# Three buffers for the overflow weights of a two-layer mixture-of-experts decoder, with fewer buffers for overflow rows and results

### Which function is being tuned?

```python
def hierarchical_moe(xn, rg_w, rg_b, re_w, re_b, w_gate, w_up, w_down):
    ...
    expert_id = g_idx[:, None] * EXPERTS_PER_GROUP + top_i      # top-2 in the token's group
    combine = jnp.sum(jax.nn.one_hot(expert_id, N_EXPERTS) * top_w[..., None], axis=1)
    out = jnp.zeros_like(t)
    for e in range(N_EXPERTS):                                  # D = 1024, F = 256
        hdn = jax.nn.silu(t @ w_gate[e]) * (t @ w_up[e])
        out = out + (hdn * combine[:, e:e + 1]) @ w_down[e]
    return out.reshape(shape)
```

### What was edited?

The overflow weights get a third buffer (a second `wov`), and the gather for block j waits for the down projection of block j-3. The gather for block 2 is issued right behind that for block 1, ahead of the first unit. The buffers of overflow rows go from five to three, those of tail results from four to two, those of overflow results from two to one; the waits follow.

```diff
-                wov = sb(st, "wov", [128, 6144], BF16)
-                xo = [sb(st, "xo%d" % i, [128, D], BF16) for i in range(5)]
+                wov = [sb(st, "wov%d" % i, [128, 6144], BF16) for i in range(2)]
+                xo = [sb(st, "xo%d" % i, [128, D], BF16) for i in range(3)]
...
-                yh = [sb(st, "yh%d" % i, [128, D // 4], F32) for i in range(4)]
-                yo = [sb(st, "yo%d" % i, [128, D], F32) for i in range(2)]
+                yh = [sb(st, "yh%d" % i, [128, D // 4], F32) for i in range(2)]
+                yo = [sb(st, "yo%d" % i, [128, D], F32) for i in range(1)]
...
-                    return arena[:, 3, :] if i % 2 == 0 else wov[:, :]
+                    return arena[:, 3, :] if i % 3 == 0 else wov[i % 3 - 1][:, :]
...
-                    pool.wait_ge(S("turn"), turn_id[("o", l, j - 5)] + 1 if j >= 5 else 0)
+                    pool.wait_ge(S("turn"), turn_id[("o", l, j - 3)] + 1 if j >= 3 else 0)
...
-                    pool.wait_ge(S("down"), unit_o[(l, j - 2)] + 1 if j >= 2 else 0)
-                    gather(w_of("o", j), o_rw[l][:, j:j + 1], wcat_d[l][:], NE * 128 - 1).then_inc(S("wo%d" % (j % 2)), 16)
+                    pool.wait_ge(S("down"), unit_o[(l, j - 3)] + 1 if j >= 3 else 0)
+                    gather(w_of("o", j), o_rw[l][:, j:j + 1], wcat_d[l][:], NE * 128 - 1).then_inc(S("wo%d" % (j % 3)), 16)
...
                     load_wo(1)
+                    load_wo(2)
...
-                            if i + 2 < J:
-                                load_wo(i + 2)
+                            if i + 3 < J:
+                                load_wo(i + 3)
                             if late:
                                 load_w(l, late, 1)
                                 late = 0
                             if seq[k - 1][0] == "m":
                                 store_tail(seq[k - 1][1])
                             pool.wait_ge(S("y67"), G0 + k + 1)
-                            scatter(ys[:], o_rx[l][:, i:i + 1], yo[g % 2][:].bitcast(I32), NSLOT - 1).then_inc(S("yo%d" % (g % 2)), 16)
+                            scatter(ys[:], o_rx[l][:, i:i + 1], yo[0][:].bitcast(I32), NSLOT - 1).then_inc(S("yo0"), 16)
...
-                        act.wait_ge(S("yh%d" % (g % 4)), 16 * (g // 4))
+                        act.wait_ge(S("yh%d" % (g % 2)), 16 * (g // 2))
...
-                        act.wait_ge(S("yo%d" % (g % 2)), 16 * (g // 2))
-                        nc.scalar.activation(out=yo[g % 2][:], in_=ps[:, 3072:4096], func=AF.Copy).then_inc(S("y67"), 1)
+                        act.wait_ge(S("yo0"), 16 * g)
+                        nc.scalar.activation(out=yo[0][:], in_=ps[:, 3072:4096], func=AF.Copy).then_inc(S("y67"), 1)
...
-                    nc.vector.memset(wov[:].bitcast(F32), 0.0).then_inc(S("table"), 1)
+                    nc.vector.memset(wov[0][:].bitcast(F32), 0.0)
+                    nc.vector.memset(wov[1][:].bitcast(F32), 0.0).then_inc(S("table"), 1)
```

More of the change, by code:

```diff
@@ L937, in w_of @@
                         return arena[:, gm(l, i) % 3, :]
-                    return arena[:, 3, :] if i % 2 == 0 else wov[:, :]
+                    return arena[:, 3, :] if i % 3 == 0 else wov[i % 3 - 1][:, :]
                 def wo_landed(j):
-                    return 16 * ((j // 2 + 1) + ((NOV[0] + 1 - j % 2) // 2 if l else 0))
+                    return 16 * ((j // 3 + 1) + ((NOV[0] + 2 - j % 3) // 3 if l else 0))
                 def wait_weights(kind, i, part):
@@ L948, in wait_weights @@
                     else:
-                        pe.wait_ge(S("wo%d" % (i % 2)), wo_landed(i))
+                        pe.wait_ge(S("wo%d" % (i % 3)), wo_landed(i))
                 def load_xh(t):
@@ L964, in store_tail @@
                     pool.wait_ge(S("y67"), unit_m[(l, i)] + 1)
-                    scatter(ys.rearrange("n (q d) -> (n q) d", q=4), r_out[:, i:i + 1], yh[g % 4][:].bitcast(I32),
-                            4 * NSLOT - 1).then_inc(S("yh%d" % (g % 4)), 16)
+                    scatter(ys.rearrange("n (q d) -> (n q) d", q=4), r_out[:, i:i + 1], yh[g % 2][:].bitcast(I32),
+                            4 * NSLOT - 1).then_inc(S("yh%d" % (g % 2)), 16)
                 def moe_sp():
@@ L991, in load_xo @@
                     g = go(l, j)
-                    pool.wait_ge(S("turn"), turn_id[("o", l, j - 5)] + 1 if j >= 5 else 0)
-                    gather(xo[g % 5][:].bitcast(U16), o_rx[l][:, j:j + 1], xs[:], NSLOT - 1).then_inc(S("xo%d" % (g % 5)), 16)
+                    pool.wait_ge(S("turn"), turn_id[("o", l, j - 3)] + 1 if j >= 3 else 0)
+                    gather(xo[g % 3][:].bitcast(U16), o_rx[l][:, j:j + 1], xs[:], NSLOT - 1).then_inc(S("xo%d" % (g % 3)), 16)
                 def load_wo(j):
-                    pool.wait_ge(S("down"), unit_o[(l, j - 2)] + 1 if j >= 2 else 0)
-                    gather(w_of("o", j), o_rw[l][:, j:j + 1], wcat_d[l][:], NE * 128 - 1).then_inc(S("wo%d" % (j % 2)), 16)
+                    pool.wait_ge(S("down"), unit_o[(l, j - 3)] + 1 if j >= 3 else 0)
+                    gather(w_of("o", j), o_rw[l][:, j:j + 1], wcat_d[l][:], NE * 128 - 1).then_inc(S("wo%d" % (j % 3)), 16)
                 def moe_pool():
@@ L1004, in moe_pool @@
                         load_xh(t)
-                    for i in range(5):
+                    for i in range(3):
                         mm = nc.gpsimd.memset(xo[i][:].bitcast(F32), 0.0)
@@ L1008, in moe_pool @@
                     pool.wait_ge(S("cleared"), l + 1)
-                    for j in range(5):
+                    for j in range(3):
                         load_xo(j)
@@ L1015, in moe_pool @@
                         for kk in (0, 1, 2, 3) if k == 0 else (k + 3,):
-                            if kk < K and seq[kk][0] == "o" and seq[kk][1] + 5 < J:
-                                load_xo(seq[kk][1] + 5)
+                            if kk < K and seq[kk][0] == "o" and seq[kk][1] + 3 < J:
+                                load_xo(seq[kk][1] + 3)
                             if kk < K and seq[kk][0] == "m" and seq[kk][1] % 4 == 0 and seq[kk][1] + 8 < NE:
@@ L1027, in moe_pool @@
                             if i + 3 < NE and i + 3 not in COPIED[l]:
-                                if k + 1 < K and seq[k + 1][0] == "o" and seq[k + 1][1] + 2 < J:
+                                if k + 1 < K and seq[k + 1][0] == "o" and seq[k + 1][1] + 3 < J:
                                     late = i + 3
@@ L1061, in XT_pe @@
                         g = go(l, i)
-                        pe.wait_ge(S("xo%d" % (g % 5)), 16 * (g // 5 + 1))
-                        turn_pe(("o", l, i), xo[g % 5])
+                        pe.wait_ge(S("xo%d" % (g % 3)), 16 * (g // 3 + 1))
+                        turn_pe(("o", l, i), xo[g % 3])
                         return
@@ L1164, in DN_act @@
                         g = gm(l, i)
-                        act.wait_ge(S("yh%d" % (g % 4)), 16 * (g // 4))
-                        nc.scalar.activation(out=yh[g % 4][:], in_=ps[:, 3072:3328], func=AF.Copy).then_inc(S("y67"), 1)
+                        act.wait_ge(S("yh%d" % (g % 2)), 16 * (g // 2))
+                        nc.scalar.activation(out=yh[g % 2][:], in_=ps[:, 3072:3328], func=AF.Copy).then_inc(S("y67"), 1)
                     else:
                         g = go(l, i)
-                        act.wait_ge(S("yo%d" % (g % 2)), 16 * (g // 2))
-                        nc.scalar.activation(out=yo[g % 2][:], in_=ps[:, 3072:4096], func=AF.Copy).then_inc(S("y67"), 1)
+                        act.wait_ge(S("yo0"), 16 * g)
+                        nc.scalar.activation(out=yo[0][:], in_=ps[:, 3072:4096], func=AF.Copy).then_inc(S("y67"), 1)
                 def moe_act():
@@ L1243, in ys_landed @@
             nm, no = NE * (l + 1), NOV[0] + (NOV[1] if l else 0)
-            return [("%s%d" % (w, p), 16 * ((n + 1 - p) // 2)) for w, n in (("ym", nm), ("yo", no)) for p in range(2)] + [
-                ("yh%d" % p, 16 * (nm // 4)) for p in range(4)]
+            return [("%s%d" % (w, p), 16 * ((n + q - 1 - p) // q)) for w, n, q in (("ym", nm, 2), ("yo", no, 1), ("yh", nm, 2)) for p in range(q)]
         def phase_stream():
```

### Where does the old version spend its time?

One profiled execution on the slowest core, in us unless ns is written; L12 is line 12 of the kernel. 1 busy time (PEld: TensorE's weight loads), 2 busy tenths in 40 slices (PEclk: granted clock), 3 DMA queues, 4 the chain that ended last, 5 costly groups with the idle time before them and its releaser, 6 DMA issues.

```text
span 1689.5 us, 34489 instructions; the slowest of 8 cores (1672.0 to 1689.7 us)
## 1 busy us (share of the span) xinstructions
PE 1216.7 (72%) x11752; PEld 953.3 (56%) x11752; DVE 823.5 (49%) x2005; ACT 686.2 (41%) x1134; POOL 685.5 (41%) x899
## 2 busy tenths in 40 slices
PE   3899899982567677675378888888627877787553
PEld 2798688862456566554245555564526666566442
DVE  1566567755122233222458789886532322222277
ACT  2454345431223233222457766766413333232353
POOL 3011323334434445333255455443354544443562
PEclk9999899985789899888589999997759999998865
DMA  9999898894679899896999965555857999999695
GB/s 160 225 165 175 138 138 113 135 174 114 141 187 249 173 227 231 184 230 196 270 141 162 156 153 119 114 100 99 175 145 185 222 236 231 229 230 241 205 320 200
DMA packets 107214, 307.98 MB, mean 182 GB/s; under 512 B 38906, under 2 KB 49554, under 8 KB 95988
## 3 DMA queue, kind: packets, MB, share of 16 engines
q0 software_dynamic: 62576, 179.88, 61.5%
q1 hardware_dynamic: 44468, 125.91, 21.8%
HBM read 566.11 MB, written 161.48 MB: 431 GB/s over the span
## 4 chain that ended last, share of the span: by engine, by line
PE 42%; DMA 25%; DVE 14%; issue 11%; ACT 4%; POOL 2%; DVEq 1%; another core or an unknown queue 0%; ACTq 0%; POOLq 0%; SPq 0%
PE psb L1092 12%; DMA sb_wov<-wcat,sb_o_rw 9%; DMA sb_arena<-wcat,sb_o_rw 8%; PE psb L734 7%; PE psb L1115 4%; PE psb L401 4%; PE psb L1451 3%; PE psb L1055 3%; PE psb L746 2%; DMA sb_y<-ys,sb_slot 2%; DMA sb_arena<-w_in 2%; PE psb L1502 2%; DMA sb_QQ<-wq 1%; PE psb L312 1%; DVE sb_rp L1629 1%
## 5 line engine op out<-in xcount | busy, mean ns | idle before, releaser
L1208 DVE TENSOR_TENSOR sb_hd<-psb,sb_sil 128x256 bf16<-128x256 f32 (+1 forms) x128 | 58.6, 458 | 451.0 <-PE psb L1092 342.7
L734 PE MATMUL psb<-sb_xnA,sb_arena 128*128 128x256 bf16 (+1 forms) x1728 | 203.5, 280 | 22.4 <-DMA sb_arena<-w_in 13.5
L734 PEld LDWEIGHTS psb<-sb_xnA,sb_arena 128*128 128x128 bf16 x1728 | 170.0, 104 | 46.2 <-issue 24.2
L1092 PE MATMUL psb<-sb_xT,sb_arena 128*128 128x160 bf16 x2048 | 158.6, 234 | 14.9 <-issue 11.6
L1092 PEld LDWEIGHTS psb<-sb_xT,sb_arena 128*128 128x128 bf16 x2048 | 142.5, 99 | 32.5 <-issue 31.4
L1156 ACT ACTIVATE sb_sil<-psb 128x256 f32<-128x256 f32 (+1 forms) x128 | 52.6, 411 | 203.2 <-PE psb L1092 190.2
L156 POOL DMA_INDIRECT sb_xo<-xs,sb_o_rx x64 | 66.4, 1037 | 162.5 <-PE psb L1055 128.0
L1092 PE MATMUL psb<-sb_xU,sb_arena 128*128 128x128 bf16 x1056 | 77.2, 241 | 72.9 <-DMA sb_arena<-wcat,sb_o_rw 71.8
L1092 PE MATMUL psb<-sb_xU,sb_wov 128*128 128x128 bf16 x992 | 74.4, 245 | 70.4 <-DMA sb_wov<-wcat,sb_o_rw 64.9
L1092 PEld LDWEIGHTS psb<-sb_xU,sb_arena 128*128 128x128 bf16 x1056 | 72.3, 109 | 85.5 <-issue 83.5
L1147 ACT ACTIVATE sb_xT<-psb 128x1024 bf16<-128x1024 bf16 x64 | 65.5, 1024 | 135.4 <-PE psb L1055 124.3
(11 more groups left out here) (224 smaller groups left out, 2758.9 us busy)
## 6 DMA issues: line engine op xcount, KB each, us to landing
wb<-wcat POOLq DMA_DIRECT2D x99, 512.0 KB, 13.4
sb_arena<-wb SPq DMA_DIRECT2D x33, 1024.0 KB
ys<-sb_ym SPq DMA_DIRECT2D x64, 512.0 KB
sb_arena<-wcat POOLq DMA_DIRECT2D x31, 1024.0 KB
sb_arena<-wb SPq DMA_DIRECT2D x33, 512.0 KB
sb_xg<-xs SPq DMA_DIRECT2D x64, 256.0 KB
sb_arena<-wcat POOLq DMA_DIRECT2D x31, 512.0 KB
sb_h<-xT POOLq DMA_DIRECT2D x8, 1024.0 KB
```

Source lines behind the costliest of these rows:

```text
L734: mm = nc.tensor.matmul(ph(bank, half, n), lhsT=wcol(j, c, part), rhs=xn[ti % 2][:, c, :n], start=(c == 0), stop=(c == NCH - 1))
L1092: mm = nc.tensor.matmul(ps[:, bank * 512 + f * n:bank * 512 + (f + 1) * n], lhsT=w_[:, col:col + 128], rhs=x_[:, c, 0:n], start=(c == 0), ...
L1208: nc.vector.tensor_tensor(out=hd[G % 2][:, :, 0:n], in0=ps[:, 1536:1536 + 2 * n].rearrange("p (f x) -> p f x", f=2), in1=sil[G % 2][:, :, ...
```

### How long did it take before?

| | |
|---|---|
| runs, us | 1692.79, 1702.08, 1725.21 |
| profiled execution, us | 1691.46, span of its slowest core 1689.7 |
| spans of the 8 cores, us | 1672.0 to 1689.7 |
| busy share of the span | PE 72%, DVE 49%, ACT 41%, POOL 41% |
| GpSimd's queue (software_dynamic) | 179.88 MB, 61.5% of 16 engines' span |
| SP's queue (hardware_dynamic) | 125.91 MB, 21.8% |
| chain that ended last | PE 42%, DMA 25%, DVE 14%, issue 11% |
| of it, gathers of overflow weights | into `wov` 9%, into the arena 8% |

### Did it help?

New time over old: 1.0523, so slower.

The changed kernel takes 1800.26 us (median of 4 runs, 1777.79 to 1815.44) against 1709.51 us for the kernel before (4 runs, 1692.79 to 1725.21). The ratio is 1.0523, with a 95% interval of 1.0442 to 1.0605: slower. The profiled execution took 1777.79 us, against 1691.46 us before.

A forecast was written before the change was run, and what follows sets the result against it. The prediction took transfers to set the pace in the two expert stages, with the DMA engines busy. Savings of 10, 3 and 5 us made 18 us off 1702 us, giving 1684 us, range 1655 to 1722.

The forecast's parts named there:

- The wait for the store will grow, but mostly while PE would have waited for weights anyway, since one gather is still queued then.: At eviction into the single result buffer: the wait, 5.2 us in 6 times before, grows mostly during PE's waits for weights.
- The store sits behind the gather for block j+3, and a gather took 14.42 us from issue to landing.: In the queue, block j's store comes after block j+3's gather; a gather took 14.42 us at DMA share 1.00.
- Where the DMA share is already 1.00, a third weight buffer only lets a transfer queue earlier, and the wait stays.: In expert-stage stretches with busy DMA engines (1440 to 1490 us), no bytes are removed, so PE's wait for weights remains.
- The third buffer lets gathers use idle DMA time, worth 18 us.: In both expert stages, gathers issued earlier fill idle DMA time, saving 10, 3 and 5 us, 18 us in all.
- the term taken for the start of the first stage: First expert stage: block 2's gather, issued with block 1's, uses idle DMA time and saves 10 of a 19.45 us wait.
- Three buffers of overflow rows are enough.: For overflow rows: three buffers suffice, since they are filled three blocks, about three gathers, ahead; no cost was counted.
- If eviction, store issue and landing come in series, about 1 us for each of 64 blocks, 1748 us.: Rival: the single result buffer puts these in series with gathers, adding 64 us; slower by over 2% had chance 0.15.

### Why was the prediction wrong?

The prediction was 1684 us, a little faster; the kernel took 1800.26 us, 1.0523 of before (1.0442 to 1.0605). **The main cause is the single buffer of overflow results.** ScalarE cannot move a block's result out of PSUM before the store of the block before has landed; it waited 283.6 us for that (5.2 us before), and PE behind it 230.8 us. With the single buffer alone put into the kernel before, the time rose to 1.0444 (1.0282 to 1.0606) and ScalarE's wait to 285.4 us; with the second buffer put back into the changed kernel, the time fell to 0.9771 (0.9656 to 0.9885) and the wait to 46.5 us.

- *The wait for the store will grow, but mostly while PE would have waited for weights anyway, since one gather is still queued then.* This step failed, and the sum, which had no term for the single buffer, failed with it. PE's waits for gathers, 147.6 us before, left the list of its waits, and 230.8 us behind ScalarE came in. With the single buffer alone a part of the overlap was there: ScalarE waited 285.4 us, PE behind it only 72.6 us. But PE's waits for gathers stayed at 143.4 us beside it, 216.0 us in all, and the time rose all the same. The step overlooked that the next main weights are issued only after PE has gone on. When a store landed at 1488.9 us in the changed kernel, the DMA share fell from 1.02 to 0.28 and 0.21, since what was queued behind the store moved next to nothing. So such a wait puts PE and the queue in series. The second expert stage moved about the same bytes in 368.0 us instead of 311.4 us, and its DMA share fell from 0.92 to 0.75.
- *The store sits behind the gather for block j+3, and a gather took 14.42 us from issue to landing.* The order is right, but the gather is not what the store waits for. GpSimd's queue moved 23.06 MB in the second stage, of which 22.02 MB were weights of main units; one full gather would be 1.57 MB. The gathers there are nearly empty, and so are the stores. By this reading the 14.42 us from issue to landing were mostly time in the queue. With the gather issued behind the store ScalarE's wait stayed at 282.2 us and the time at 1.0379 (1.0255 to 1.0503); with the second part of the main weights issued behind the store the wait fell to 144.8 us, and two runs took 1697.26 and 1703.31 us, inside the range of the kernel before (1685.59 to 1708.98). That there were 30 waits for 64 blocks fits this, as the page counts 31 main units whose weights go through this queue; it was not tested by itself. Nor was the part of SP's queue, which moved 2.60 MB against GpSimd's 0.99 MB while the store that landed at 1488.9 us was on its way.
- *Where the DMA share is already 1.00, a third weight buffer only lets a transfer queue earlier, and the wait stays.* This did not hold either. With three weight buffers and two result buffers PE waited 8.9 us for gathers instead of 147.6 us over the whole kernel. Part of it came back as 97.4 us behind ScalarE, which waited for stores of overflow and tail results.
- *The third buffer lets gathers use idle DMA time, worth 18 us.* Right in kind, and too small: with two result buffers beside it the share from 1270 to 1550 us was 0.98, and the kernel was 2.29% (1.15 to 3.44%) or about 39 us faster than before. In the changed kernel itself the term taken for the start of the first stage, 10 of 19.45 us, did not come: a wait of 19.64 us for the store stood in the same place.
- *Three buffers of overflow rows are enough.* Borne out in so far as with them, and with two tail buffers, the kernel was faster than before as soon as it had its second result buffer.
- *If eviction, store issue and landing come in series, about 1 us for each of 64 blocks, 1748 us.* This rival had the right mechanism with the wrong price: ScalarE waited 283.6 us in 30 waits, 9.5 us each, since the price is not the store's issue but what is ahead of it in the queue.

The Trainium skill, page "DMA: Bandwidth & Descriptors", section "Two DMAs through the same engine are not ordered", says that descriptors within one queue of one DMA engine start in order. The trace is in line with it: a store, issued 2.2 us after a 0.5 MB load in a stage whose stores move next to nothing, landed 12.1 us after its issue, as the engines fell idle.

### What carries over to other kernels?

Read a landing time together with the bytes its queue moved: a store or gather that moves next to nothing can still wait for what was issued ahead of it on its queue (12.1 us here), and its time then tells of that load, not of itself. Before taking a buffer from a result, ask what stands ahead of its store in the queue, and whether the wait stops PE and with it the issue of the next transfers. The wait of the engine that moves the result out says little by itself: ScalarE waited 283.6 us for stores in the changed kernel and 235.4 us with two result buffers, but PE behind it 230.8 us and 97.4 us, and the times were 1.0523 and 0.9771 of before. Trading a result buffer for a deeper prefetch replaced PE's wait for one tile by a longer one for another; having both made the kernel 2.29% faster.

### What was not expected of the hardware?

Indirect stores, in a stage in which all of them together moved at most 1.04 MB, took 9.71 to 16.03 us to land where the chain shows them. That is about as long as the 0.5 MB loads issued just ahead of them (13.0 us from issue to landing, the median of that stage).

After such a wait PE can run on at the lower of its two clock levels: it had been idle for 6.83 us before 1490.18 us, and in the stretch from 1491 to 1494 us the granted clock was 0.50, which is 1.2 GHz. In the chain the gate and up projections of the main unit behind this wait took 4.38 us, against 2.32 us for such a unit in the kernel before. But there the overflow units paid behind their waits for gathers: theirs took 3.57 us behind the gather at 1416.89 us, and 1.95 us elsewhere. Over the whole kernel PE's busy time in these projections rose from 157.2 to 203.2 us for main units and fell from 154.4 to 133.2 us for overflow units, about 25 us more in all.
